# Weight tiles of a hybrid decoder layer: every odd tile issued by POOL on the software queue

**Profile.** How to read it: one execution, slowest core, us unless ns; L and a number is a source line. 1 busy time by engine, 2 the same in 40 slices (tenths; PEclk the granted TensorE clock), 3 DMA queues, 4 the chain that set the end, 5 groups by cost and what they waited for, 6 DMA issues and landing times.

```text
span 437.1 us, 7581 instructions; the slowest of 8 cores (430.3 to 437.1 us)
## 1 busy us (share of the span) xinstructions
PE 349.6 (80%) x3198; PEld 236.6 (54%) x3198; DVE 183.6 (42%) x389; ACT 168.5 (39%) x294; POOL 97.3 (22%) x92
## 2 busy tenths in 40 slices
PE   0387799979997999798548569898999876979954
PEld 0355768768876778171213228687766455546500
DVE  3963243459669786211102879998110000000100
ACT  3621142137627884200102026685655443434200
POOL 2301000007810000000000128534554332433000
PEclk9999699989999999966675666899999998999969
DMA  8999999999999999999999999999999999999993
GB/s 195 316 332 329 341 344 331 322 324 325 346 344 340 340 325 346 344 334 348 346 346 340 325 345 321 332 337 340 341 337 330 324 334 334 345 329 343 340 328 128
DMA packets 23047, 142.83 MB, mean 327 GB/s; under 512 B 4689, under 2 KB 5346, under 8 KB 6151
## 3 DMA queue, kind: packets, MB, share of 16 engines
q1 hardware_dynamic: 11996, 83.27, 56.6%
q0 software_dynamic: 9216, 58.46, 39.4%
q10 hardware_dynamic: 1802, 0.63, 0.8%
HBM read 150.72 MB, written 0.28 MB: 345 GB/s over the span
## 4 chain that ended last, share of the span: by engine, by line
DMA 51%; PE 23%; DVE 17%; ACT 3%; issue 2%; SPq 2%; POOL 1%; ACTq 0%; POOLq 0%; DVEq 0%
DMA ring<-in_tiles 28%; DMA slot<-in_peer_u,rows_once 16%; PE bank L462 8%; DMA slot<-in_peer_v,rows_moved 7%; PE bank L769 3%; DVE ring_lo L1138 3%; PE bank L476 2%; PE bank L448 2%; PE bank L449 2%; PE bank L452 2%; DVE spread L1463 2%; PE bank L779 2%; DVE found L1407 1%; DVE found L1408 1%; DVE at_row L1448 1%
## 5 line engine op out<-in xcount | busy, mean ns | idle before, releaser
L1068 ACT COPY rowsT<-bank 128x512 f32<-128x512 f32 x128 | 66.6, 600 | 47.2 <-PE bank L769 47.0
L769 PEld LDWEIGHTS bank<-consts,slot 128*128 128x128 f32 x512 | 60.4, 150 | 31.0 <-DMA slot<-in_peer_u,rows_once 18.9
L769 PE MATMUL bank<-consts,slot 128*128 128x128 f32 x512 | 67.7, 290 | 11.1 <-DMA slot<-in_peer_u,rows_once 10.7
L448 PE MATMUL bank<-h_hi,w_hi 128*128 128x256 f32 x128 | 39.6, 309 | 27.4 <-DVE ring_lo L1138 27.4
L448 PEld LDWEIGHTS bank<-h_hi,w_hi 128*128 128x128 f32 x128 | 27.2, 212 | 33.5 <-DVE ring_lo L1138 20.4
L903 ACT CAST w_hi<-ring 128x1024 fp32r<-128x1024 f32 x24 | 24.2, 1044 | 51.5 <-DMA ring<-in_tiles 42.6
L1552 DVE TENSOR_TENSOR acted<-acted,own_weight 128x32 f32<-128x32 f32 x32 | 5.3, 213 | 91.0 <-ACT acted L1082 90.9
L1619 POOL DMA_INDIRECT slot<-in_peer_u,rows_once x28 | 31.6, 1128 | 35.7 <-PE bank L851 14.3
L476 PE MATMUL bank<-ring,hnT 128*32 128x256 f32 x256 | 26.1, 561 | 16.2 <-DMA ring<-in_tiles 15.6
L449 PE MATMUL bank<-h_lo,w_hi 128*128 128x256 f32 x128 | 38.8, 303 | 0.0
L452 PE MATMUL bank<-h_hi,ring_lo 128*128 128x256 f32 x128 | 38.6, 302 | 0.0
(11 more groups left out here) (324 smaller groups left out, 546.3 us busy)
## 6 DMA issues: line engine op xcount, KB each, us to landing
ring<-in_tiles SPq DMA_DIRECT2D x76, 1024.0 KB, 29.6
xT<-in_xT SPq DMA_DIRECT2D x4, 512.0 KB, 7.6
small<-in_small SPq DMA_DIRECT2D x1, 922.0 KB, 26.1
bias<-bias_rows ACTq DMA_DIRECT2D x4, 128.0 KB, 15.1
slot<-in_peer_u,rows_once POOLq DMA_INDIRECT x28, 27.4
slot<-in_peer_v,rows_once POOLq DMA_INDIRECT x16, 29.1
slot<-in_peer_v,rows_moved POOLq DMA_INDIRECT x16, 34.7
out<-y_rows SPq DMA_DIRECT2D x1, 256.0 KB, 2.0
```

Of the source, the lines that this page charges most:

```text
L448: pe.matmul(dst, hi[:, at], h_hi[:, c], start=(c == 0), stop=False)
L769: mm = pe.transpose(bank[:, b, P * (c % 4):P * (c % 4 + 1)], slot[SLOT_OF[n]][:, P * c:P * (c + 1)], eye)
L1068: act.copy(rowsT[:, i % TURNED, 4 * b:4 * (b + 1)].rearrange("p c r -> p (c r)"), bank[:, b])\
```

**Timings so far.**

- time, median of 3 runs: 439.43 us (438.74 to 440.09)
- profiled execution: its time, and the span of its slowest core: 438.9 us, 437.1 us
- PE / PEld / DVE / ACT / POOL busy: 80% / 54% / 42% / 39% / 22%
- DMA, mean of the span: 142.83 MB, 327 GB/s
- chain that ended last, by engine: DMA 51%, PE 23%, DVE 17%, ACT 3%, issue 2%
- of it, transfers of weight tiles (`ring<-in_tiles`): 28%

**Computes.**

```python
h = rmsnorm(x, attn_norm_g)
proj = jnp.einsum('btd,de->bte', h, w_in)        # q, k/v of three branches, gates, u, v
...
o_nsa = nsa_attention(q, kc, vc, ks_, vs_, kw, vw, gate, rel_bias)
o_sg = spatial_gating(u, v, sg_ln_g, sg_ln_b, sg_w, sg_b)
mix = jnp.concatenate([rmsnorm(o_nsa, out_norm_nsa), rmsnorm(o_sg, out_norm_sg)], axis=-1)
x = x + jnp.einsum('btm,md->btd', mix, w_out)
x = x + peer(rmsnorm(x, ffn_norm_g), peer_w_query, peer_sub_keys, peer_u, peer_v)
# peer: 8 heads x top 16 of 16384 experts for each token, rows of peer_u and peer_v gathered
```

**Modification.** The sync engine skips the odd tiles; POOL issues them, with the same waits, between its other work: tile 1 at its start, 3 to 9 after it has made its copies of x, 11 to 33 ahead of the v tiles' splits, 35 and 37 between those splits, 39 to 75 after them and ahead of the gathers.

```diff
@@ sync engine
-                elif n >= RING:
+                elif n >= RING and n % 2 == 0:
 
                     sp.wait_ge(tile_used, n - RING + 1)
-                sp.dma_start(ring[n % RING][:], tiles[n]).then_inc(tile_in[n % RING], 16)
+                if n % 2 == 0:
+                    sp.dma_start(ring[n % RING][:], tiles[n]).then_inc(tile_in[n % RING], 16)
@@ POOL
+            def odd_tiles(first, end):
+
+                for n in range(first | 1, end, 2):
+                    if RING - X_SLOTS <= n < RING:
+                        pool.wait_ge(x_added, 4)
+                    elif n >= RING:
+                        pool.wait_ge(tile_used, n - RING + 1)
+                    pool.dma_start(ring[n % RING][:], tiles[n]).then_inc(tile_in[n % RING], 16)
+
             pool.wait_ge(attn_g_in_s, 16)
+            odd_tiles(0, 2)
             for j in range(4):
...
             pool.memset(ones, 1.0).then_inc(ones_set, 1)
+            odd_tiles(2, RING - X_SLOTS)
...
             pool.tensor_tensor(w_s, w_s, along(con("causal"), SG_HEADS, OWN), ALU.mult).then_inc(sg_w_ready, 1)
 
+            odd_tiles(RING - X_SLOTS, AT["v", 0] + RING - 1)
             for k in range(FIRST_V, FIRST_SGV):
+                if k % 2 == 0:
+                    n = AT[SPLIT_TILES[k // 2]] + RING - 1
+                    odd_tiles(n, n + 1)
                 whole, rest = split_half(k)
                 pool.wait_ge(w_hi_ready, k + 1)
                 pool.tensor_tensor(rest, whole, hi_half(k)[:].bitcast(F32), ALU.subtract).then_inc(w_split_pool, 1)
 
+            odd_tiles(AT["v", 3] + RING, N_TILES)
             pool.wait_ge(valued, 1)
```

**Estimate beforehand.** Where the change acts, the transfers themselves were taken to bound the kernel. 0 us in the stream plus 0 to 1 us left over from start and end gave 440.0 us, range 436.5 to 445.0 us.

**After the run.** The kernel now needs 0.65% more time.

The kernel with the change takes 443.23 us (median of 37 runs, 439.41 to 453.61) against 439.41 us before (37 runs, 437.85 to 441.94). The ratio is 1.0065, with a 95% interval of 1.0048 to 1.0081: slower by some 2.9 us; runs in which a die was disturbed are left out of it, but not of the medians, so it gives 442.3 us and not 443.23.

What follows compares the result with a forecast made beforehand.

Steps and rivals of the forecast that it cites:

- the likeliest case: Whole kernel: time within 0.3% of the kernel before, chance 0.45, against 0.2 for faster and 0.35 for slower.
- the case named against the forecast: Around 100 to 180 us, pairs and later POOL splits use up the slack; engines run dry, 445 us; slower's chance 0.35.
- A byte costs the same on either queue: Tile transfers: both queues move bytes at nearly one rate, 337 and 339 GB/s, a 1 MB tile about 3.1 us.
- A second queue has no idle time to fill: Stages reading weights: DMA share 1.00 at 339 and 335 GB/s; moving 38 tiles gives 0 us in the stream.
- 38 issues on POOL are harmless: On POOL: the change adds 38 issues, most falling where POOL is idle.
- Tiles will also land in pairs, so the earlier one of a pair comes up to 3.1 us later: Tile landings on two queues: the earlier tile of each pair delayed by up to 3.1 us, on compute only.
- The v sums start 1.5 to 3 us later: PE's v sums, before at 103.24 us: start 1.5 to 3 us later, from one 2.47 us POOL split and an issue.
- the slack of 7.7 us: Tile buffers: about 9.5 of 12 tiles in flight at 29.6 us from issue to landing, leaving 2.5 tiles, 7.7 us.
- Both delays lie on compute only: Paired landings and later v sums: covered by slack, ending at a tile's transfer at 178.38 us; 0 us in the stream.
- That reorders bytes and shortens nothing: From 249 us on: last odd tiles stand ahead of the first gathers on one queue instead of sharing engines; no gain.

**Why the time fell into the predicted range, and the likeliest case did not come.**

The forecast was 440.0 us, as good as no change, with 436.5 to 445.0 us as the range; measured were 443.2 us and a ratio of 1.0065 (442.3 us by the ratio). The range held because it reached up to the case named against the forecast: landing in pairs and POOL's later splits use up the slack, the engines run dry for one tile and more, 445 us. That mechanism is what came, at about half its price, 2.9 us instead of 5.6. The forecast itself had put it at nothing.

**A byte costs the same on either queue: right.** A packet of 8 KB took 383 ns before (280 to 400 us, software queue) and 383 ns on the hardware queue (100 to 180 us). With the change the packets took 421.2 us of the mean core's time, before 421.6 us. With all 76 tiles issued by POOL in order, twice the change's dose, the ratio was 1.0000 (0.9988 to 1.0013). The Trainium skill says in "DMA: Bandwidth & Descriptors", Rules for kernel authors, that spreading transfers over the issuing engines does not help bandwidth, as all run on the same 16 DMA engines and interleave. The trace agrees: the packets took 421 us of engine time on one queue of tiles and on two.

**A second queue has no idle time to fill: right.** The DMA share was 1.00 before in the stages that read weights.

**38 issues on POOL are harmless: right for their own time.** They took 0.54 us each, 20.4 us in all, and 40.6 us for all 76 cost nothing. What they wait for is another matter, below.

**"Tiles will also land in pairs, so the earlier one of a pair comes up to 3.1 us later": the step that failed, by its size.** It took the two queues to run level. They do not. From 20 to 100 us POOL's queue and the sync queue moved 1616 and 1470 packets of 8 KB on the mean core, so the engines share out nearly evenly; but behind tile 4 the sync queue also carries 1 MB of small parameters and bucket constants. An estimate: 1 MB at half of 338 GB/s is 6 us. Tiles 4 and 5 landed together (32.0 and 32.6 us), tile 6 at 45.8 and tile 7 at 38.8, tile 22 at 97.1 and tile 23 at 90.0. The earlier one of the pair comes 6.3 us later than before (90.8), twice the term. Up to tile 32 the gap does not close, as each queue gets a new tile only when one of its own has been used. The Trainium skill says in "DMA: Bandwidth & Descriptors", Queues, rings and completion order, that each DMA engine takes packets in turn from the queues for which it has work; the nearly even counts of the two queues agree with it. With that megabyte moved from the sync queue to POOL's, tile 23 was the late one, 8.5 us behind tile 22: the gap is set by the bytes on each queue.

**The v sums start 1.5 to 3 us later: right as a wait, too small as a delay.** PE waits 3.2 us ahead of them for POOL's issue and split; a second such wait of 3.3 us at v tile 2 was overlooked. With the late tile 22 the v sums start 9.3 us later (111.68 instead of 102.37 us on the core that is slowest with the change) and end 13 us later (139.1 instead of 126.1 us, median of the cores). Of these 13 us about half is the late tiles (PE ends tile 23 7.2 us later on that core) and half the two waits (6.5 us). That is more than the slack of 7.7 us that the forecast had worked out from the 12 buffers and the 29.6 us from issue to landing.

**"Both delays lie on compute only", 0 us in the stream: wrong.** Buffers came free too late, and the DMA engines ran dry: 3.1 us from 100 to 220 us on the mean core against 0.4 before, 8.8 against 5.9 us in the whole. This is the loss in the profiled execution. No tile was issued from 123.3 to 133.7 us, and the next one landed 7.3 us after its issue, where the median was 27.5 us. Both delays seem to be needed for it: with POOL's splits put ahead of its issues the middle was dry for 0.6 us, with the megabyte moved for 0.9 us, against 1.4 us for the change on the same chip, in one profile of each.

**"That reorders bytes and shortens nothing": it missed the end of the weights.** PE takes the query tiles by number, and the row numbers of the fifth gather come behind tile 72: it was issued 13 us after tile 72 had landed, at 248.2 and 261.3 us before, at 250.9 and 263.8 with the change. In the change itself the tiles are in order again by then, from tile 38 on, and the handover is only as late as the middle has made it (0.7 us dry, 1.0 before). With POOL's waits at the v tiles taken out, the middle was nearly whole (0.6 us dry), but the tiles stayed out of order to the end: tile 72 landed at 257.1 us, 8.6 us behind 71, the fifth gather came at 270.2, the engines were dry for 3.9 us from 245 to 300 us, and the ratio was 1.0106 (1.0077 to 1.0135). With the megabyte moved as well the v sums ended at 129.6 us, tile 71, which PE takes first, landed 2.0 us behind 72, the engines were dry for 3.8 us at the handover, and the ratio was still 1.0080. So POOL's waits did two things in the change: they added to the delay in the middle, and the pause that came of it ended the disorder.

**The main cause** is the order of arrival: on two queues of nearly equal share the tile that is needed next comes 6 to 7 us late, behind one that is not needed yet. In the change as it is, the two waits for POOL at the v tiles (6.5 us) add to that before the engines run dry. The first part rests on two kernels with one queue of tiles each. All tiles on the software queue, landing by number, and POOL's splits ahead of its issues, lost nothing: 1.0000; with the same order of splits and the tiles on two queues the ratios were 1.0106 and 1.0080. All tiles on the hardware queue, issued so that each even one lands two places late and each odd one two places early (22 at 97.9 us, as with the change), lost 1.76% (1.0156 to 1.0196), with dry stretches from 120 to 140 us (share 0.82 on one core) and from 260 to 280 us (0.81). That is a stronger dose: the gap is 11.1 us between tiles 22 and 23 instead of 7.1, it lasts to the end, and one engine's waits in that order hold up other tiles. It shows that disorder alone, without a second queue, costs time, not how much of the 0.65% it makes. Two queues whose tiles land in order were not run; against a price of their own speaks only that the packets' time did not grow (421.6 and 421.2 us).

What stays open: how the 0.65% divides between the late tiles and POOL's waits, and between the middle and the handover. In the first profile of the change all extra dry time lies in the middle. On another chip the change lost the same, but its profiled execution, one of the shorter ones, had 1.4 us in the middle and 6.2 us in all, hardly more than the 5.9 of the kernel before on the first chip; no profile of the kernel before was taken on that chip.

**What to carry to other kernels.**

A stream of tiles that is read in order and keeps the DMA engines busy is best kept on one queue: here a second one added no bandwidth and broke the order, by about the time that the difference of the bytes ahead on the two queues takes at half the rate. Which queue it was made no difference: all 76 tiles on the software queue ran as fast as on the hardware queue. And where a delay seems to be covered by buffers, look at both ends of the stream: a ring covers lateness while it holds tiles, but not at the point where the result on one of the last tiles decides what is loaded next.

**What the runs showed of the hardware that was not expected.**

- Moving one megabyte from one of two busy queues to the other moved the gap between them by some 15 us (from 22 behind 23 by 7.1 us to 23 behind 22 by 8.5 us, in profiles of two chips; by 12.1 us, from 3.6 to -8.5, within one chip), not by 3.
- POOL issued a 1 MB tile in 0.54 us, less than the 1.0 us of most of its indirect gathers.
- The chips differ by more than the change: the kernel before took 439.4, 440.9 and 444.9 us in the three sets of runs, and with the change as it is, 8 KB packets from 280 to 400 us took 389 ns on the slowest chip and 383 ns in the first profile.
